# A decoder layer in one launch: modulation applied after the transpose, the gate applied on the way out of PSUM, the item list built in pieces

## The diff under test

It has three parts and some moves that go with them.

- **Scale and shift on the transposed h.** The rows of h are only normed by their own factor and transposed; their x is loaded ahead of chunks 1 to 3 of `w_ada`. A chunk's four partial products (in four bands of 32 partitions of a bank) are copied out whole and multiplied, as weights, by a 0/1 matrix `fold`, which adds the four bands and gives the nine modulation rows as columns. Scale and shift are then put on hT by a per-partition multiply and add, one of eight 128x512 blocks at a time, and the first product waits block by block. `w_gu` comes in two halves. The products that broadcast the scale and shift rows are gone.
- **Gate at PSUM, sums begin as the residual.** `moe_sums` is filled with the residual x2 of the prompt rows, the shared expert is added to it by four accumulating DMAs, and an item's rows are multiplied by a row of scales (g2 for prompt rows, 1 for sample rows, made by ScalarE for each item) as VectorE takes them out of PSUM; before, ScalarE and VectorE copied one half each. At the end a prompt tile is the sum of its two places; only the sample tile is still gated and added to its residual. All second places are loaded directly; before, two of the five were added by accumulating DMAs.
- **List in pieces.** The table of the loop's items is built in the items 2 to 5; before, it was built ahead of the first item.

```diff
-            sp.dma_start(mod[0:9, :], I["b_ada"][0].partition_broadcast(9)).then_inc(s_bada, 16)
-            sp.dma_start(nrm[:, 0, :], I["norm1"][0].partition_broadcast(9)).then_inc(s_nrm, 16)
-            sp.dma_start(nrm[:, 1, :], I["norm2"][0].partition_broadcast(9)).then_inc(s_nrm, 16)
-            for c in range(1, 4):
-                load_ada(c)
+            with nc.allow_non_contiguous_dma(reason="3072 numbers, once"):
+                b_cols = I["b_ada"][0].rearrange("(s q k) -> s q k", s=6, k=KD)
+                sp.dma_start(bias_shT, b_cols[0]).then_inc(s_cols, 16)
+                sp.dma_start(bias_scT, b_cols[1]).then_inc(s_cols, 16)
+                sp.dma_start(norm1T, I["norm1"][0].rearrange("(q k) -> q k", k=KD)).then_inc(s_cols, 16)
             for t in range(4):
                 sp.dma_start(x_sb[:, t, :], I["x_prompt"][0, t * P:(t + 1) * P, :]).then_inc(s_x[t], 16)
             sp.dma_start(x_sb[0:NS, 4, :], I["x_sample"].rearrange("b s d -> (b s) d")).then_inc(s_x[4], 16)
-            sp.dma_start(w_gu, wi[:, :, 1024:2048]).then_inc(s_wgu, 16)
+            for c in range(1, 4):
+                load_ada(c)
+            sp.dma_start(w_gu[:, :, 0:512], wi[:, :, 1024:1536]).then_inc(s_wgu, 16)
             sp.wait_ge(s_adam, 2)
             load_ada(4)
+            sp.dma_start(w_gu[:, :, 512:1024], wi[:, :, 1536:2048]).then_inc(s_wu, 16)
+            sp.dma_start(mod[0:9, 2 * D:], I["b_ada"][0, 2 * D:].partition_broadcast(9)).then_inc(s_bada, 16)
+            sp.dma_start(nrm, I["norm2"][0].partition_broadcast(9)).then_inc(s_bada, 16)
             sp.dma_start(arena[:, CST + 2 * P:CST + C_W], I["consts"][:, 2 * P:C_W]).then_inc(s_consts, 16)
...
-                sp.dma_start(x2_dram[t * P:t * P + ROWS[t], :], x_sb[0:ROWS[t], t, :]).then_inc(s_xst, 16)
+                dst = sums if t < 4 else x2_dram
+                sp.dma_start(dst[t * P:t * P + ROWS[t], :], x_sb[0:ROWS[t], t, :]).then_inc(s_xst, 16)
...
-            def store_shared(n):
-                sp.wait_ge(s_ya, n + 1)
-                sp.wait_ge(s_yb, n + 1)
-                sp.dma_start(sums[n * P:n * P + ROWS[n], :], Y[0:ROWS[n], n % 2, :]).then_inc(s_ysh[n % 2], 16)
-
+            sp.wait_ge(s_mst, 48)
+            sp.wait_ge(s_x2, 8)
+            load_mod_row(5, bcG)
...
                 load_gate_up(n, FIRST_SLOTS[n])
                 load_down(n, FIRST_SLOTS[n])
+                if n == 0:
+                    store_h2(3)
+            store_h2(4)
...
-            store_shared(0)
...
-            store_shared(1)
-            store_shared(2)
...
                 for r, q, before in LOADS:
@@ -694,18 +703,17 @@
                 for j in range(2):
                     sp.reg_mov(free[j], i * 2 + (NT + N_ST - 1 + j))
             sp.wait_ge(s_dm, NT + LAST_USE[X_SLOT] + 1)
-            sp.dma_start(bcA, I["norm_f"].partition_broadcast(P)).then_inc(s_nf, 16)
-            for t in range(NT):
-                sp.dma_start(x_sb[0:ROWS[t], t, :], x2_dram[t * P:t * P + ROWS[t], :]).then_inc(s_nf, 16)
+            sp.dma_start(normf, I["norm_f"].partition_broadcast(P)).then_inc(s_nf, 16)
+            sp.dma_start(x_sb[0:NS, 4, :], x2_dram[SEQ:NTOK, :]).then_inc(s_nf, 16)
...
             sp.wait_ge(s_sca, trips * 32 + (16 + 16 * N_ST))
             for t in END_ORDER:
                 sp.dma_start(yin[0:ROWS[t], t, :], sums[t * P:t * P + ROWS[t], :]).then_inc(s_yin[t], 16)
-                if t in END_DIRECT:
...
+            def add_shared(n):
+
+                if n == 0:
+                    pool.wait_ge(s_xst, 16 * NT)
+                pool.wait_ge(s_ya, n + 1)
+                pool.wait_ge(s_yb, n + 1)
+                pool.dma_start(sums[n * P:n * P + P, :], Y[:, n % 2, :],
+                               accum_op=ALU.add).then_inc(s_ysh[n % 2], 16)
+
+            add_shared(0)
+            add_shared(1)
             gather(0, 0)
+            add_shared(2)
             gather(1, 1)
+            add_shared(3)
...
                 if w >= 1:
                     scatter(w - 1, (w - 1) % 2)
             pool.wait_ge(s_table, 1)
@@ -802,13 +827,6 @@
                     scatter(i * 2 + (N_ST - 3 + j), 1 - j)
                     gather(i * 2 + (N_ST + j), j)
...
-            def broadcast(n, i):
-
-
-                for f in range(2):
-                    if i > 0:
-                        pe.wait_ge(s_bcs, 2 * (i - 1) + f + 1)
-                    mm(bank[(3, 7)[f]][:, :], const("psel", rows=9), seg(n, 9)[:, f * 512:(f + 1) * 512],
-                       start=True, stop=True).then_inc(s_bcm, 1)
...
-                ada_rows(c)
-            pe.wait_ge(s_modv, 2)
-            broadcast(1, 0)
-            ada_rows(3)
-            pe.wait_ge(s_modv, 4)
-            broadcast(0, 1)
-
             def transposes(src, rows, banks, done):
...
+            def h_tile(t):
                 pe.wait_ge(s_hb, t + 1)
                 if t >= 2:
-                    pe.wait_ge(s_hTs, t - 1)
+                    pe.wait_ge(s_hTr, t - 1)
                 transposes(hb[0:ROWS[t], t % 2, :], ROWS[t], H1_BANKS[t % 2], s_hTm)
-            pe.wait_ge(s_bcs, 4)
-
-            pe.wait_ge(s_hTs, NT)
+
+            def mod_columns(c):
+
+                pe.wait_ge(s_modv, c + 1)
+                at = 64 * (ADA_ORDER[c] % 2)
+                pv = partials[:, c % 2, :].rearrange("p (q k) -> p k q", k=KD)
+                for k in range(KD):
+                    ins = mm(bank[(3, 7)[c // 2]][at:at + 64, k * 9:(k + 1) * 9], pv[:, k, :], const("fold", 9),
+                             start=True, stop=True, tile_position=(0, at))
+                ins.then_inc(s_mT, 1)
+
+            ada_rows(0)
+            h_tile(0)
+            h_tile(1)
+            mod_columns(0)
+            ada_rows(1)
+            h_tile(2)
+            h_tile(3)
+            mod_columns(1)
+            ada_rows(2)
+            h_tile(4)
+            mod_columns(2)
+            ada_rows(3)
+            mod_columns(3)
+            pe.wait_ge(s_hTr, NT)
             pe.wait_ge(s_wgu, 16)
             GB = (0, 1, 2, 6)
             for i in range(16):
@@ -886,7 +909,11 @@
                     pe.wait_ge(s_gv, i - 3)
                 elif i >= 12:
                     pe.wait_ge(s_uv, i - 11)
+                if i == 8:
+                    pe.wait_ge(s_wu, 16)
                 for k in range(KD):
+                    if i == 0:
+                        pe.wait_ge(s_hTs, k + 1)
                     ins = mm(bank[GB[i % 4]][:, 0:HALF], w_gu[:, k, n * P:(n + 1) * P],
                              hT[:, k, f * HALF:(f + 1) * HALF], start=(k == 0), stop=(k == KD - 1))
                 ins.then_inc(s_gum, 1)
@@ -900,7 +927,6 @@
                     if t == 0:
                         pe.wait_ge(s_wqkv, 16)
                         pe.wait_ge(s_uv, 8)
...
+            def row_scales(w, par):
+                act.wait_ge(s_mk, w + 1)
+                act.wait_ge(s_ya, w + NT)
+                act.wait_ge(s_yb, w + NT)
+                A(bcB, bcG, ACT.Identity, scale=kinds[:, par, 0:1], bias=kinds[:, par, 1:2]).then_inc(s_scale, 1)
 
             def xT_copy(w, par):
...
+            def keep_partials(c):
+
+                dve.wait_ge(s_adam, c + 1)
+                if c >= 2:
+                    dve.wait_ge(s_mT, c - 1)
+                V.tensor_copy(partials[:, c % 2, :], bank[ADA_BANK[c]][:, :]).then_inc(s_modv, 1)
+
+            def normed_rows(t):
+                R = ROWS[t]
+                if t >= 2:
+                    dve.wait_ge(s_hTm, t - 1)
+                TS(hb[0:R, t % 2, :], x_sb[0:R, t, :], rstd[0:R, t:t + 1], None, ALU.mult).then_inc(s_hb, 1)
+
+            keep_partials(0)
             variance(slice(0, NT), s_ssq, NT, s_var, s_std, 1)
             ch.link(V.reciprocal(rstd[:, 0:NT], rstd[:, 0:NT]))
-
-            def h_rows(t, scale, shift, done, shift_broadcast=None):
+            dve.wait_ge(s_csT, 1)
+            normed_rows(0)
+            normed_rows(1)
+            keep_partials(1)
+            normed_rows(2)
+            normed_rows(3)
+            keep_partials(2)
+            normed_rows(4)
+
+            def columns(v):
+                return v.unsqueeze(2).broadcast_to([P, KD, 9])
+
+            dve.wait_ge(s_cols, 48)
+            dve.wait_ge(s_mT, 2)
+            ch.link(STT(out=scale1T, in0=bv(3, KD, 9), scalar=1.0, in1=columns(bias_scT), op0=ALU.add, op1=ALU.add))
+            ch.link(TT(scale1T, scale1T, columns(norm1T), ALU.mult))
+            keep_partials(3)
+            dve.wait_ge(s_mT, 4)
+            ch.link(TT(shift1T, bv(7, KD, 9), columns(bias_shT), ALU.add))
+            dve.wait_ge(s_hTr, NT)
+            sample = hT[:, :, SEQ:NTOK]
+            ch.link(TT(sample, sample, scale1T[:, :, 0:NS], ALU.mult))
+            ch.do(TT(sample, sample, shift1T[:, :, 0:NS], ALU.add))
+            for k in range(KD):
+                TS(hT[:, k, 0:SEQ], hT[:, k, 0:SEQ], scale1T[:, k, NS:NS + 1], shift1T[:, k, NS:NS + 1],
```

(110 more changed lines are left out.)

166 lines of the change are left out of this document (72 added, 94 removed).

## What the kernel has to compute

```python
def trunk(x, c, ...):
    mod = jnp.dot(silu(c), w_ada) + b_ada                 # 1024 x 6144 weights, one row per sequence (9 in all)
    sh1, sc1, g1, sh2, sc2, g2 = jnp.split(mod, 6, axis=-1)
    h = rmsnorm(x, norm1) * (1.0 + sc1[:, None]) + sh1[:, None]
    y, r_new, p_new = mixer(h, ...)                       # h @ w_in (1024 x 2048), ..., @ w_out
    x = x + g1[:, None] * y
    h = rmsnorm(x, norm2) * (1.0 + sc2[:, None]) + sh2[:, None]
    x = x + g2[:, None] * moe(h, ...)                     # shared expert + 8 of 64 experts for each row
    return rmsnorm(x, norm_f), ...
```

## Baseline

| | |
|---|---|
| median of 3 runs | 1017.63 us (1016.54 to 1020.3) |
| profiled execution: time, span | 1018.95 us, 1017.0 us |
| TensorE matmul (PE) busy | 880.8 us, 87% |
| VectorE (DVE) busy | 333.1 us, 33% |
| ScalarE (ACT) busy | 175.8 us, 17% |
| GpSimd (POOL) busy | 156.8 us, 15% |
| mean granted TensorE clock | 0.944 of full speed |
| DMA | 304.45 MB, mean 299 GB/s |

### Its profile

The page is one execution under the profiler, slowest core; times in us unless marked ns, Lnnn a source line. Parts: engine busy times, 40 slices in busy tenths (PEclk is TensorE's granted clock), DMA queues, the critical chain, the costliest instruction groups (busy, mean ns, idle before and its releaser), DMA issues. The chain is left out here.

```text
span 1017.0 us, 13559 instructions
## 1 busy us (share of the span) xinstructions
PE 880.8 (87%) x4807; PEld 407.9 (40%) x4807; DVE 333.1 (33%) x889; ACT 175.8 (17%) x370; POOL 156.8 (15%) x130
## 2 busy tenths in 40 slices
PE   3689999989999989999999999898986988989940
PEld 0267644554554444433333333333332433434420
DVE  2634233463456532222212222222221221222228
ACT  1410011020021111211111211111111111111112
POOL 0000073000000002221112221212221221212210
PEclk9789999989999989999999999999997998989985
DMA  9987422062348779899999999999999999998946
GB/s 279 400 329 207 166 76 84 1 258 99 123 202 310 298 305 345 325 378 364 381 360 347 379 396 372 382 362 354 399 392 375 388 392 357 395 370 307 385 132 201
DMA packets 69309, 304.45 MB, mean 299 GB/s; under 512 B 9613, under 2 KB 14941, under 8 KB 44136
## 3 DMA queue, kind: packets, MB, share of 16 engines
q1 hardware_dynamic: 47578, 209.64, 53.0%
q0 software_dynamic: 13888, 37.31, 14.3%
q10 hardware_dynamic: 7776, 56.63, 13.7%
HBM read 281.69 MB, written 35.19 MB: 312 GB/s over the span
## 5 line engine op out<-in xcount | busy, mean ns | idle before, releaser
L1117 PE MATMUL bank<-arena 128*32 128x512 f32 (+2 forms) x1616 | 368.8, 629 | 24.0 <-DMA arena<-in_w_exp_up 22.6
L1117 PEld LDWEIGHTS bank<-arena 128*32 128x32 f32 (+2 forms) x1616 | 121.9, 139 | 228.0 <-issue 223.0
L1139 PE MATMUL bank<-arena 128*32 128x512 f32 (+2 forms) x808 | 174.4, 596 | 3.7 <-ACT arena L1434 3.0
L787 POOL DMA_INDIRECT moe_sums<-arena x44 | 77.1, 1751 | 401.3 <-DVE arena L1956 359.0
L1139 PEld LDWEIGHTS bank<-arena 128*32 128x32 f32 (+2 forms) x808 | 57.7, 133 | 85.0 <-issue 80.8
L1764 DVE TENSOR_TENSOR arena<-arena,bank 128x256 f32<-128x256 f32 x48 | 20.3, 422 | 189.2 <-ACT arena L1428 189.2
L1779 DVE COPY arena<-bank 128x512 f32<-128x512 f32 x48 | 33.2, 693 | 139.9 <-PE bank L1139 139.8
L870 PEld LDWEIGHTS bank<-arena 128*128 128x128 f32 (+1 forms) x440 | 56.5, 195 | 46.8 <-issue 21.9
L870 PE MATMUL bank<-arena 128*128 128x128 f32 (+1 forms) x440 | 64.6, 292 | 11.1 <-DVE arena L1559 7.1
L775 POOL DMA_INDIRECT arena<-h_rows,arena x46 | 47.6, 1036 | 150.4 <-DVE arena L1940 125.7
L890 PE MATMUL bank<-arena 128*128 128x260 f32 x256 | 61.1, 399 | 0.4 <-issue 0.4
(11 more groups left out here) (242 smaller groups left out, 552.0 us busy)
## 6 DMA issues: line engine op xcount, KB each, us to landing
arena<-in_w_exp_gate SPq DMA_DIRECT2D x64, 1024.0 KB, 12.0
arena<-in_w_exp_up SPq DMA_DIRECT2D x64, 1024.0 KB, 26.9
arena<-in_w_exp_down ACTq DMA_DIRECT2D x54, 1024.0 KB, 11.9
arena<-in_w_ada SPq DMA_DIRECT2D x12, 2048.0 KB, 10.8
arena<-in_w_exp_down SPq DMA_DIRECT2D x10, 1024.0 KB, 13.2
arena<-in_w_in SPq DMA_DIRECT2D x2, 4096.0 KB, 23.6
arena<-in_w_out SPq DMA_DIRECT2D x1, 4096.0 KB, 13.7
arena<-moe_sums SPq DMA_DIRECT2D x6, 512.0 KB, 6.2
```

Of the source, the lines that this page charges most:

```text
L787: pool.indirect_dma_start(out=sums, out_offset=bass.IndirectOffsetOnAxis(ap=sidx[:, par:par + 1], axis=0), in_=Y[:, (par + NT) % 2, :], in ...
L1117: ins = mm(out[c:c + m], xT[:, k, c:c + m], gu_w[q][:, :, k, :], start=(k == 0), stop=(k == KD - 1), tile_position=(0, c))
L1139: ins = mm(bank[2 + f][c:c + m, :], aT[:, par, k, c:c + m], dn_w[q][:, k, f * 512:(f + 1) * 512], start=(k == 0), stop=(k == 1), tile_posi ...
```

## Expected

The prediction took TensorE to bound the kernel until about 980 us, then VectorE alone. Its terms, front -13, VectorE's half +8, list and 2 MB -3, end -8, sum to -16 us: 1001 us, range 985 to 1014.

## Timing with the edit

Run time went down by 0.56%.

The changed kernel takes 1012.63 us (median of six runs, 1010.68 to 1015.58) against 1017.12 us for the kernel before, run beside it: a ratio of 0.9944, 95% interval 0.9922 to 0.9967. It is faster by about 4.5 us (0.44% by the medians, 0.56% by the ratio of the runs); the forecast was 16 us. The profiled execution has a span of 1013.2 us (1017.0 before).

A forecast was written before the change was run, and what follows sets the result against it.

The forecast's parts named there:

- the front: Stage before the experts: transposes move into the wait for modulation weights, broadcast products go; 21 us gained, about 8 back, net -13 us.
- The list: Experts: building the list is mostly hidden already, so moving it brings 1 us.
- the transposes and the broadcast products out of the path: Front, between modulation and first product: transposes 6.7 and 5.8 us, broadcast products 5.7 and 3.0 us; 21 us gained.
- 8 us back: Front: x landing ahead of three weight chunks, 5 us; last chunk's copy, eight small products and first scaled block, some 3 us.
- the loading of x ahead of the chunks: Front: x, 2 MB, lands ahead of three weight chunks, an estimated cost of 5 us.
- VectorE's second half: Experts: 0.69 us ahead of the selection at 22 or more waits adds 15 us, weight waits return about half: +8 us.
- The 2 MB that are no longer loaded near the end: Experts: the residual's 2 MB, no longer loaded near the end, bring perhaps 2 us.
- The end: End stage: two passes of about 1.22 us for each of four prompt tiles go, 9.8 us, less some: -8 us.
- The rival of the forecast: Experts: all 48 items pay 0.7 us and as much again, +67 against -24, about 1060 us; chance of slower 0.08.

## Looking back

### Why the prediction was wrong

It had the direction right and the size wrong: 16 us forecast, 4.5 us measured. **The main cause: the front, up to the end of the products with `w_gu`, gained 1.0 us where 13 us were forecast. It won 5.7 us at the first of these products and gave 4.7 us back in TensorE's wait for the next modulation weights. The list (the table of the loop's items, now built in the items 2 to 5) won 6.8 us at the first expert item and lost 7.4 us by item 6, so that only the shorter end stage (5.7 us in the profiles) is left.** That the list's part was given back in two waits is shown by one move: with the list's two groups of small products put behind their item's second half of gate and up, the kernel took 0.9884 of the time before instead of 0.9944, 6 us less.

The terms of the forecast beside the two profiled executions, in us (minus is gained):

```
                                                forecast   profiles
front, to the end of the products with w_gu        -13       -1.0
list, from there to item 6                          -1       +0.6
items from 6 on: VectorE's half, 2 MB less to load  +6       +2.3
end, behind TensorE's last product                  -8       -5.7
sum                                                -16       -3.8
```

- **The front, forecast at -13 us, gave -1.0 us. This is the step that failed.** The forecast took the transposes and the broadcast products out of the path, 21 us, and put 8 us back. The removal happened: from the product of the last chunk of scale and shift to the first product with `w_gu` it took 23.8 us before and 8.0 us after. But the transposes were to move into the wait for the modulation weights, and three of the four groups of `fold` products were given no price, and in that wait there was no room for them. The first normed rows were ready at 22.3 us; from then on transposes (3.54, 2.06 and 1.04 us) and three groups of `fold` products (2.1 us each) stood in TensorE's program between the chunks' products, so the last chunk, landed at 33.3 us, was multiplied at 41.5 us, 10.1 us later than before. The forecast had 5 us for that, for the loading of x ahead of the chunks; the landing came only 2.0 us later. So the products with `w_gu` began at 49.5 us instead of 55.2, 5.7 us earlier. Of that, 4.7 us went in the next 80 us, which the forecast did not look at: chunk 5 of the modulation weights was asked for 6.6 us earlier than before and landed only 1.7 us earlier, because it stood in the queue behind 4 MB of other weights, and TensorE waited 7.4 us for it where it had waited 2.6 us. With those 4 MB asked for behind chunks 5 and 6, that wait fell to 1.6 us, and one of 4.1 us came up at chunk 7. With them behind chunks 6 and 8 the products ended 4 us earlier. The front was bound by the order of the queue as well as by TensorE's work; the forecast had taken only the work. That TensorE's program held the last chunk back is read from the timeline; no run changed it.
- **The list, forecast at -1 us, won 6.8 us and lost it again.** The forecast took the sum of small waits as the price. The kernel before paid it twice: waits of 2.34 and 1.18 us, and behind them products partly at half the clock (8 products in 5.60 us instead of 3.60). The changed kernel pays the same way in items 3 and 5, with waits of 2.09 and 3.94 us, and 32 products in 4.95 and 5.34 us instead of 3.64. With the list put back ahead of the first item, the kernel took 0.9957 of the time before, and the intervals of the two overlap: the move as it was made is worth about 1 us or nothing. That the forecast's 1 us came out near is luck: it stands for 6.8 us won and about as much lost.
- **VectorE's second half, forecast at +8 us.** VectorE now takes both halves of an item's rows out of PSUM, ahead of the selection that TensorE waits for. From item 6 to TensorE's last product the changed kernel lost 2.3 us. With ScalarE copying the second half again (ungated, and with half the row of scales to make), TensorE's waits for the selection fell from 26.9 to 16.6 us, its waits for weights rose from 26.7 to 31.3 us, and the ratio went from 0.9944 to 0.9918. The mechanism was right and the size was off: the exchange moves the waits for the selection by about 10 us and not 15, and of that 4.6 us come back as waits for weights and another 4.6 us as slower products of TensorE (480.5 us busy instead of 475.9 for the same products). By the ratios 2.6 us are left, uncertain by about 4.
- **The 2 MB that are no longer loaded near the end, forecast at -2 us,** were not isolated. The kernel moves 302.3 MB instead of 304.5, and TensorE's waits for weights did not fall with it: 26.7 us after, 22.6 before.
- **The end, forecast at -8 us, gave -5.7 us.** Eight passes of 1.22 us over prompt tiles go, but two come: the sums of two tiles, made by accumulating DMAs before, are now VectorE's (four adds instead of two). Six passes are 7.3 us; VectorE's busy time from 980 us on fell from 23.8 to 18.2 us, with its second half of the last item (0.68 us) in it. From the last product to the end of the span it is 37.1 us before and 31.4 us after, and 30.6 to 31.5 us in the profiles of all six experiments.
- **The rival of the forecast** (all 48 items paying 0.7 us twice, 1060 us) did not come: the waits for the selection are 25.6 us before and 26.9 us after.
- **What stays open.** That a lead won at the front carries to the end is not settled, and so neither is that the 12 us missing there would have been 12 us at the end: with both moves (the list's products later, the 4 MB behind chunks 6 and 8) the ratio was 0.9855, 0.0029 under that of the list's move alone, but the intervals overlap. Why TensorE's last product comes 1.9 us later, although item 26 was 3.3 us early, was not isolated. Nor was it why the waits for the selection rose by only 1.3 us from the kernel before, when giving ScalarE the second half back takes 10 us off them.

The waits of the list cost more than their length because TensorE's granted clock fell behind them. It was full in the 2.1 us ahead of 397.1 us, in which TensorE waited, and 0.73 of full on the mean from 398.3 to 403.3 us; it was full again in the wait ahead of 427.3 us, and 0.68 from 428.2 to 433.5 us. In the front, the 16 products of a chunk take 1.91 us at the full clock and 3.60 us at half (granted 0.50 from 74.8 to 78.4 us, behind the 7.37 us wait), a factor of 1.88, close to the two levels of 2.4 and 1.2 GHz. The Trainium skill, "TensorE: Matmul & The Clock Gate", section "What's actually happening", says that the clock is passed either in full or at half; the trace agrees, with those two durations. A wait is not all that matters: the product of chunk 3 took 3.60 us too (granted 0.50 from 41.5 to 45.1 us), with no wait ahead of it, behind small transposes and `fold` products; and behind waits of 2.45 and 2.21 us, at 521.8 and 548.9 us, 32 products took 3.64 us at the full clock. What decides it was not isolated.

### What to carry to other kernels

When work is moved off the start of a path, look up what the engine meets next: the next wait in its program, and the landing time of what it waits for. A landing that hangs on the order of the queue does not move with the engine, and swallows the lead: here a chunk asked for 6.6 us earlier landed 1.7 us earlier. When work is to move into a wait, look up when its own input is ready and how much of the wait is left by then. When small products are threaded through a pipeline of an engine that works in order, put them where their inputs have long been ready: here the same small products cost 6 us more ahead of the selection than behind the next group of products.

### What was new of the hardware

- Waits of 2 us can cost more than themselves. Behind one of 2.09 us, 32 products took 4.95 us, and behind one of 3.94 us they took 5.34 us, where 3.64 us is usual; in the kernel before it was 5.34 us behind a wait of 1.49 us. It does not always come: behind waits of 2.45 and 2.21 us the same number of products took 3.64 us.
- A 128x1024 fp32 multiply by one scalar for each partition took 0.75 us on VectorE (`L1586`), where adding two 128x1024 tiles took 1.21 us (`L2096`):

```profile
L1586 DVE TENSOR_SCALAR arena<-arena 128x1024 f32<-128x1024 f32 x4 | 2.8, 750 | 0.0
```

The Trainium skill, "VectorE: DVE Perf Modes", section "The perf-mode tier table (the rule you actually need)", has fp32 `tensor_scalar` in SBUF at twice the rate of `tensor_tensor`; the trace agrees in the direction, with 0.75 against 1.21 us, a factor of 1.6 and not 2.
- The accumulating indirect DMA of one item took 12.2 us from issue to landing in the median of its 44 issues, most of them while the weights streamed, and 4.8 us for the last item, issued at 984.2 us, when they no longer did.
